# A fused three-layer block on one core: filling matmuls behind a step's second half in the second block's global attention, and three softmax scalings of the first layer on ScalarE

### What is the reference?

```python
# first layer, 8 + 8 heads; the rows of probabilities are divided by their sum
p = jax.nn.softmax(logits, axis=-1).astype(v.dtype)

# second block
ya = window_attn(aq, ak, av, cak, cav, sink_a[l])
yb = global_attn(bq, bk, bv, cbk, cbv)
...
def global_attn(q, k, v, ck, cv):     # every query against 256 context and 512 own keys
    ...
    k_all = jnp.concatenate([ck, k], axis=1)
    v_all = jnp.concatenate([cv, v], axis=1)
    ...
# inside it, for each block of 128 queries
    p = jax.nn.softmax(s, axis=-1)[..., :k.shape[1]].astype(v.dtype)
    return jnp.einsum('bkgqj,bjkd->bqkgd', p, v).reshape(B_, Lq, HQ * hd)
...
x_mix = x + m_lat[:, :, 2] * merge_branches(ya, yb, yc, gates, w_branch[l], w_out[l])
```

### Which lines change?

Two numbers. `shared` gives ACT both heads in steps 2, 10 and 14 of the first layer too; DVE keeps one head in step 6 alone of the first sixteen. And PE's `beside` gets late = 1.

```diff
     def shared(a, s):
-        return () if a.layer else (0, 1) if s < 16 and s % 4 != 2 else (1,)
+        return () if a.layer else (0, 1) if s < 16 and s != 6 else (1,)
...
         gens = {}
-        beside(pe_wide(pe), lambda: ticks(gens, pe_heads, pe, 0, 1))
+        beside(pe_wide(pe), lambda: ticks(gens, pe_heads, pe, 0, 1), 1)
         pe_recurrence(pe, gens)
```

### What does the profiler show before the change?

How to read it: one execution, slowest core, us unless ns; L and a number is a source line. 1 busy time by engine, 2 the same in 40 slices (tenths; PEclk the granted TensorE clock), 3 DMA queues, 4 the chain that set the end, 5 groups by cost and what they waited for, 6 DMA issues and landing times. The chain is left out here.

```text
span 2288.1 us, 30696 instructions
## 1 busy us (share of the span) xinstructions
PE 2275.4 (99%) x12062; PEld 1885.6 (82%) x12062; DVE 1439.4 (63%) x2322; ACT 1108.1 (48%) x1802; POOL 401.8 (18%) x302
## 2 busy tenths in 40 slices
PE   9999999999999999999999999999999999999998
PEld 8877788888888777888888878888888889888887
DVE  7898569858653666773677575657778335543543
ACT  6666654324434554542444366775555234432442
POOL 0013222202210001221221131001102122210222
PEclk9999999999999999999999999999999999999999
DMA  5222144433422223443342231011112332332231
GB/s 192 74 84 84 56 166 140 164 106 124 153 87 101 84 70 115 166 163 122 111 160 98 94 104 59 11 49 56 56 52 74 128 115 83 111 107 87 92 113 62
DMA packets 70223, 233.06 MB, mean 102 GB/s; under 512 B 8032, under 2 KB 10208, under 8 KB 69952
## 3 DMA queue, kind: packets, MB, share of 16 engines
q1 hardware_dynamic: 70080, 231.11, 30.3%
HBM read 224.18 MB, written 4.28 MB: 100 GB/s over the span
## 5 line engine op out<-in xcount | busy, mean ns | idle before, releaser
L491 PE MATMUL psum<-hH,wH 128*128 128x512 f32 (+1 forms) x1824 | 725.9, 398 | 0.4 <-ACT vR L964 0.4
L493 PE MATMUL psum<-hH,wL 128*128 128x512 f32 (+1 forms) x1824 | 708.7, 389 | 0.0
L492 PE MATMUL psum<-hL,wH 128*128 128x512 f32 (+1 forms) x1824 | 708.0, 388 | 0.0
L478 DVE TENSOR_TENSOR wL<-raw,wH 128x1024 fp32r<-128x1024 f32 (+2 forms) x353 | 445.3, 1261 | 359.9 <-ACT wH L473 358.8
L473 ACT ACTIVATE wH<-raw 128x1024 fp32r<-128x1024 f32 (+2 forms) x353 | 363.6, 1031 | 500.0 <-PE psum L493 473.1
L493 PEld LDWEIGHTS psum<-hH,wL 128*128 128x128 f32 x1824 | 342.3, 188 | 70.8
L491 PEld LDWEIGHTS psum<-hH,wH 128*128 128x128 f32 x1824 | 342.8, 188 | 69.2 <-issue 3.5
L492 PEld LDWEIGHTS psum<-hL,wH 128*128 128x128 f32 x1824 | 343.2, 188 | 61.1 <-issue 0.5
L2088 POOL TENSOR_TENSOR sg<-sg,cv 128x512 f32<-128x512 f32 x66 | 95.0, 1440 | 677.3 <-ACT sg L1915 677.3
L491 PE MATMUL psum<-gH,wH 128*128 128x512 f32 x506 | 197.0, 389 | 0.0
L493 PE MATMUL psum<-gH,wL 128*128 128x512 f32 x506 | 196.9, 389 | 0.0
(11 more groups left out here) (426 smaller groups left out, 3593.5 us busy)
## 6 DMA issues: line engine op xcount, KB each, us to landing
raw<-in_up SPq DMA_DIRECT2D x132, 512.0 KB, 3.2
raw<-in_dn SPq DMA_DIRECT2D x48, 704.0 KB, 4.1
raw<-in_win SPq DMA_DIRECT2D x56, 512.0 KB, 3.2
mbuf<-in_wmod SPq DMA_DIRECT2D x48, 512.0 KB, 3.3
raw<-in_we SPq DMA_DIRECT2D x33, 512.0 KB, 3.5
tm<-toep SPq DMA_DIRECT2D x32, 256.0 KB, 4.3
raw<-in_wo SPq DMA_DIRECT2D x32, 256.0 KB, 2.6
raw<-in_wq SPq DMA_DIRECT2D x16, 512.0 KB, 3.3
```

What stands on the lines that cost most here:

```text
L478: ve.do.tensor_tensor(flat_of(wLb, n), flat_of(rawb, n), flat_of(wHb, n).bitcast(F), ALU.subtract).then_inc(*w_lo.up(n))
L491: pe.do.matmul(o, H[:, k, :], high(k), start=k == 0, stop=False)
L492: pe.do.matmul(o, H[:, k, :], low(k), start=False, stop=False)
L493: ins = pe.do.matmul(o, L[:, k, :], high(k), start=False, stop=k == kt - 1)
```

### What were the times without the change?

| | |
|---|---|
| time, median of 3 runs | 2290.18 us (2289.85 to 2290.32) |
| the profiled execution: its time / its span | 2289.93 us / 2288.1 us |
| TensorE busy, granted clock | 2275.4 us of the span (99%), 0.999 |
| VectorE, ScalarE, GpSimd busy | 1439.4, 1108.1, 401.8 us |
| DMA | 233.06 MB, mean 102 GB/s |

### What happened to the run time?

The edit hardly moved the run time (+0.26%).

| | before | changed |
|---|---|---|
| median of 10 runs each | 2290.06 us (2289.78 to 2290.34) | 2296.05 us (2295.59 to 2296.29) |
| profiled execution: time / span | 2289.93 / 2288.1 us | 2295.59 / 2293.8 us |

The ratio is 1.0026, with a 95% interval of 1.0018 to 1.0035: the changed kernel is 5.99 us slower. Forecast were 7.4 us and a time of 2297.6 us.

A forecast was written before the change was run, and what follows sets the result against it. TensorE was taken as the bound, busy 2275.4 of 2288.1 us. Terms 7.8 + 0.55 - 0.6 - 0.3 = +7.4 us on 2290.18 gave 2297.6 us, 0.32% slower; 8 in 10 within 2292.5 to 2301.5.

The forecast's parts named there:

- the hidden copy: Rival, chance 0.14 (not slower): ACT's copy stays covered, the third group follows at 0.85 us, time about 2289 to 2290.
- The late ScalarE in odd steps: Rival, chance 0.12: the exponential ahead of ACT's copy makes 7 odd steps wait 1.23 us, not 0.51; 2302.6 us.
- The faster rival: Rival, chance 0.03: hidden copy, and twelve transpositions in one run save 0.11 x 15 = 1.7 us; 2286.3 us.
- The price of a step: Global attention: each of steps 18 to 31 pays 0.56 us for the uncovered copy and late load, 7.8 us in all.
- ScalarE's reported end: At the third group's wait: the copy's full 0.60 us counts, not the 0.49 to ACT's next instruction.
- lower price of 0.45: A step's cost in us if the copy ended where ACT's next instruction starts, 0.49 behind the copy's start.
- Step 17: Global attention: the third group stays at about 1431.60, the filling moves behind it, and the next first group is 0.55 later.
- The waits for VectorE's scaling go: Global attention: TensorE's other two waits for DVE's scaling, 0.40 and 0.21 us, disappear without new ones; -0.6 us.
- Unit ends and the lost tick: Ends of filling units, up to 0.3 us each, and the recurrence's missing tick, at most 0.7, were counted as nothing.
- The sign that the prediction gave: Profile: about 15 gaps of about 0.5 us, 8 to 9 in all; stage about 7.7 longer, nothing behind it shorter.
- The first layer: Step 14's 0.33 us arrives at TensorE's 1.05 wait at 205.53; -0.3 us, between 0 and -1.05.
- 0.78 remains: First layer, step 10: ACT's two scalings end by 165.18 us, TensorE transposes at 165.96, so 0.78 us of slack is left.

The follow-up runs named there:

- e1: The kernel before with only TensorE's filling moved behind the third group, first layer as before: 2296.59 against 2290.32 us, +6.27.
- e3: The kernel before with the filling of steps 17 to 31 between first and second group of transpositions: 2290.24 against 2290.32 us, -0.08.
- e4: The kernel before with the filling of steps 17 to 31 ahead of all three groups of transpositions: 2297.80 against 2290.32 us, +7.48.
- e5: The changed kernel with the third groups of steps 24 to 27 in free PSUM bank 1: 2294.21 us against 2290.28 before, +3.93.
- e6: The kernel before with the filling behind the third group in steps 17 to 23 only: 2293.69 against 2290.28 us, +3.41.
- e7: The kernel before with only step 2's second scaling moved to ScalarE: 2289.64 against 2290.28 us, -0.64; by the trace -0.33.
- e8: The kernel before with only step 14's second scaling moved to ScalarE: 2290.07 against 2290.28 us, -0.21; by the trace -0.28.
- e9: The kernel before with the second scaling of steps 2 and 14 moved to ScalarE: 2289.49 against 2290.14 us, -0.65.
- e10: The kernel before with only step 10's second scaling moved to ScalarE: 2290.53 against 2290.14 us, +0.39.

### Why was the prediction right, and where not?

**The cause: right, and shown.** The change's loss is the wait for ScalarE's copy out of the first group's bank. It comes with TensorE's order alone (e1), goes when the filling moves but stays between the two groups (e3), comes back when it stands elsewhere outside of them (e4), goes when the third group has another bank with the order unchanged (e5), and counts by steps (e6). The third group waits for the bank that the first one filled, and ScalarE's copy ends later than TensorE gets there. Of the rivals, the hidden copy is refuted by the 15 waits; they add up to 8.0 us by the loads, where the prediction had said 8 to 9. The late ScalarE in odd steps did not come: the odd step 19 costs 0.44, the even step 20 costs 0.51, and the longest waits outside of step 17 show as 0.3 us (0.49 by the loads). The faster rival needed the hidden copy; its second part, a saving of 0.11 for the start of a separate run, is 0.85 + 0.53 - 1.29 = 0.09 in e5, and the filling behind it takes 0.09 longer up to the scores (1.56 against 1.47), so a step has nothing of it.

**The price of a step: too high, and this was the error of the sum.** Predicted were 0.56 us. Steps 18 to 28 cost 5.24 us, from -0.18 at 1433.88 to +5.06 at 1502.12 with step 29 costing nothing: 5.24 / 11 = 0.48. The part up to the third group was right, 1.34 us against 0.70 + 0.60 + 0.06 = 1.36. The part behind it was not. I had added 0.05 for the late weight load and counted the new order of matmuls as nothing. In step 19 the scores start 2.97 us behind the first group (1443.88 - 1440.91), before 2.52 (1443.10 - 1440.58): +0.45. The third group takes 0.41 to the filling behind it where it took 0.53 to the scores, and the filling 1.22 where it took 1.14. So behind the third group's start 0.04 is given back where I had added 0.05. The switches as such do cancel, as predicted (e5, 4.11 against 4.11 us); it is the term for the late load that failed: the group that waited takes 0.41 to the filling, in e5 without a wait 1.29 - 0.85 = 0.44. Why it is not longer, as it was in step 17 before, no run shows. Of two neighbouring steps the other one costs 0.51. 14 steps at 0.56 were 7.8 us, and the same 14 cost 6.98 - 0.44 - 0.70 = 5.84 with the vanished waits already in it.

**ScalarE's reported end is what the next engine waits for: right.** The third group starts 0.65 us behind the copy's start (1441.60 to 1442.25), not 0.49. (By the Trainium skill, page "Perfetto Trace Analysis", section "Per-engine timelines", the reported end of such an instruction is the acknowledged write, at which the semaphore is pushed; this trace agrees, 0.60 of duration and 0.05 to the start.) The prediction's lower price of 0.45 is near the measured 0.48 all the same, but that is luck: it came from the wrong end of the copy.

**Step 17: +0.55 predicted, +0.44 measured** (-0.62 to -0.18), and with a wait in front of its third group of 0.98 by the matmul and 1.22 by the load; the prediction's rows give 1431.60 - 1429.52 - 0.85 = 1.23. The third group is at 1430.97 there, 1431.60 before: moved by no more than the 0.62 that the kernel was early.

**The waits for VectorE's scaling go: right.** The 0.40 and the 0.21 are gone, and the 0.54 of step 18. Step 29, the one ahead of the 0.40, thereby costs nothing at all, and step 31 costs 0.78, most of it its extra tick (0.69). No other wait took their place. (In e4 one for VectorE's scaling was left, 0.4 us.)

**Unit ends and the lost tick: right at nothing.** No copy wait but step 17's shows as more than 0.3 us, and the filling ends 1.34 + 0.41 + 1.22 = 2.97 us behind the first group, where the prediction had 2.95. The recurrence's first transpositions are earlier by the whole tick, 0.70 us (+6.36 to +5.66), which then stays. The sign that the prediction gave, the stage about 7.7 us longer and nothing behind it shorter, forgot this tick: with it the stage is 6.98 us longer, and the recurrence 0.70 shorter.

**The first layer: the size right, the place wrong.** I had -0.3 from step 14, at the wait of 1.05 us, and that wait down to 0.7. In the changed kernel it is still there, and the gain is already made at 136 us, in step 2, where TensorE's wait for ScalarE's copy of the values (L964) went from 0.39 to 0.20. The two rows, first before:

```profile
136.06 0.50 PE L491 MATMUL psum<-hH,wH 128*128 128x512 f32 x1 [0.39 <-ACT vR L964]
```

and the changed kernel:

```profile
135.61 0.50 PE L491 MATMUL psum<-hH,wH 128*128 128x512 f32 x1 [0.20 <-ACT vR L964]
```

How step 2 gets there is in ScalarE's row of before, ahead of that copy:

```profile
130.26 0.51 ACT L1541 ACTIVATE Pr<-Sp,mn 128x256 f32<-128x256 f32 x1 [4.32 <-DVE mn L1579]
```

ScalarE's exponential waits for VectorE's minimum, and its copy of the values stands behind that exponential, so a VectorE that is 0.33 earlier makes the copy earlier. In e7 this row stands at 129.88, 0.32 earlier once the 0.06 of its start is taken off. What failed is the step "The gain is where TensorE waits for DVE": it looked for waits of TensorE for VectorE only, and put step 2 at nothing. Steps 2 and 14 do look alike, but in what they give: about 0.3 us each by itself (e7, e8), and 0.64 both together (e9). And "0.78 remains" in step 10 looked only at TensorE. What was late next there on ScalarE was its copy for GpSimd, and through it GpSimd's work moved onto VectorE's. In the changed kernel, rows as in e10:

```profile
165.25 1.29 POOL L1646 TENSOR_TENSOR qr<-qk,qr 128x512 fp32r<-128x512 f32 x1 [15.39 <-ACT qr L976]
...
165.77 1.85 DVE L478 TENSOR_TENSOR wL<-raw,wH 128x1024 fp32r<-128x1024 f32 x1
...
205.05 1.06 PE L1527 MATMUL psum<-cn,Pr 128*128 128x128 f32 x8 [1.05 <-DVE mn L1579]
```

VectorE came to the split 0.77 us earlier than before (166.54) and left it 0.14 earlier. Step 14 made 0.34 of that good again. So -0.3 of step 2, -0.3 of step 14 and +0.3 of step 10 gave the -0.3 that I had forecast from one of them. That the size came out is luck.

A further 0.14 us came at 1333 us, where an old wait of TensorE of 0.23 us disappeared. It is no work of the change: e5, which is the changed kernel up to there, still has that wait, and e3, which is the kernel before up to there, has not. First e5, then e3:

```profile
1332.82 1.10 PE L2232 MATMUL psum<-sq,cn 128*128 128x512 f32 x2 [0.23 <-ACT sq L2227]
```

```profile
1332.75 1.10 PE L2232 MATMUL psum<-sq,cn 128*128 128x512 f32 x2
```

**The sum.** The profiled execution comes to the stage at -0.62 us (0.12 from its start, 0.36 first layer, 0.14 at 1333 us), and the stage with the tick given back adds 6.98 - 0.70 = 6.28: together the span's 5.7. The start and the 1333 us are this execution's own; the change is 6.28 - 0.36 = 5.92 us, beside 5.99 by the medians. Predicted were -0.3 and +7.75. The overestimate lies in the stage, 1.47 us, most of it 14 times 0.56 - 0.48, the rest in steps 17, 29 and 31, which cost less than their terms.

**The best kernel** is before's order on TensorE with the second scaling of steps 2 and 14 on ScalarE (e9). By the trace it is 0.5 us faster at 1530 us; by its median, 0.65 us with an interval that takes in 1, this can't be told from before.

### What carries over to other kernels?

Two groups of matmuls that write the same PSUM bank need something between them as long as the reader's start plus its whole duration (here 0.70 + 0.60 + 0.05 us from the first group's start), so filling may be moved about freely only between such groups, or else the second one needs a bank of its own (with one, the changed order cost nothing, e5). When a stage keeps TensorE without waits, a step's loss is counted from start to start over the whole step, switches of matmul kind included, and multiplied by the steps. Before an operation is moved from one engine to another, look at what the receiving engine's next instruction feeds, also when the reader has slack: it may be pushed onto work that it slows.

### What had not been expected of the hardware

VectorE's difference of two 128x1024 tensors took 1.22 us by itself and 1.85 us beside GpSimd's of 128x512. The kernel before has the same in many places. Two of them, with a longer and a shorter overlap:

```profile
197.81 1.29 POOL L1646 TENSOR_TENSOR kLr<-qk,kHr 128x512 fp32r<-128x512 f32 x1 [7.26 <-ACT kHr L976]
...
198.20 1.99 DVE L478 TENSOR_TENSOR wL<-raw,wH 128x1024 fp32r<-128x1024 f32 x1
```

```profile
506.11 1.29 POOL L2090 TENSOR_TENSOR gL<-sg,gH 128x512 fp32r<-128x512 f32 x1 [0.74 <-ACT gH L1919]
507.01 1.47 DVE L478 TENSOR_TENSOR wL<-raw,wH 128x1024 fp32r<-128x1024 f32 x1 [1.38 <-ACT wH L473]
```

| | overlap with GpSimd | VectorE's duration | above 1.22 |
|---|---|---|---|
| before and e9, step 10 | none | 1.22 us | - |
| before, at 507.01 us | 0.39 us | 1.47 us | 0.25 us |
| e10, step 10 | 0.76 us | 1.85 us | 0.63 us |
| changed kernel, step 10 | 0.77 us | 1.85 us | 0.63 us |
| before, at 198.20 us | 0.90 us | 1.99 us | 0.77 us |

The overlap (GpSimd's end less VectorE's start) is each time 0.13 or 0.14 us more than what VectorE lost, as if VectorE stood still until GpSimd was done; the engine that began first, GpSimd, kept its 1.28 or 1.29 us in these rows. In the whole trace of before, this split of 128x1024 took 1.20 to 1.23 us in the 132 places with no GpSimd instruction beside it, and in the 60 with one that had begun first (overlaps of 0.29 to 1.23 us) it lost the overlap less 0.13 to 0.15. Where VectorE began first, 20 places, it kept its 1.21 to 1.23 us, and it is GpSimd's that can take longer, here 1.81 us where the same line takes 1.29 elsewhere (1761.92):

```profile
1783.83 1.23 DVE L478 TENSOR_TENSOR wL<-raw,wH 128x1024 fp32r<-128x1024 f32 x1 [2.75 <-ACT wH L473]
1784.39 1.81 POOL L3205 TENSOR_TENSOR mL<-XT,mH 128x512 fp32r<-128x512 f32 x1 [10.11 <-ACT mH L3111]
```

(The Trainium skill, page "SBUF — State Buffer", section "SBUF: two separate sides", says that VectorE with two SBUF inputs and GpSimd share a port pair as an exclusive lock, which the first takes for its whole instruction. These rows fit it, both ways round, but for the 0.13 us, which no run explains.) No run was made for this alone; e10 against e9 is the nearest to one.
